# A two-block transformer kernel in fp32 halves: staged first loads, and a final norm summed block by block

### What is the reference?

```python
def first_block(x, meta_tokens, mix_norm_g, w_in, ...):
    h = concatenate([meta, x], axis=1)
    hn = rmsnorm(h, mix_norm_g)
    proj = hn @ w_in
    q_a, k_a, v_a, cq, ckv, k_pe = split(proj, IN_SPLITS)
    out_a = neighbourhood_attention(...)
    out_b = mla_attention(cq, ckv, k_pe, ...)
    h = h + concatenate([rmsnorm(out_a), rmsnorm(out_b)]) @ w_out
    h = h + conv_glu(rmsnorm(h, ffn_norm_g), w_gate, w_up, ...) 
    return h[:, N_META:]

def second_block(x, ..., norm_final):
    h = x
    h = h + hybrid_mixer(rms_norm(h, norm_mix), ...)
    h = h + swiglu(rms_norm(h, norm_ffn), w_gate, w_up, w_down)
    return rms_norm(h, norm_final)      # h / sqrt(mean(h^2) + eps) * g
```

### What does the change do?

The first loads are put in three batches with waits on `h` between them, a quarter of `h` ahead of its weights; the split of the first two weight chunks comes after the split of the first quarter of `h`; `x_ready` is now raised for every two blocks (8 times where it was 4), and the sums of squares raise `sq_used` instead. At the end the last two loops are unrolled; blocks 0 to 11 are multiplied by the final gain on ScalarE within the last product; the last four blocks are squared one by one, and TensorE adds the four squares and `ss` in PSUM; the scale by `rstd` is four VectorE operations of four blocks each, ScalarE putting the gain on the last four blocks after it has made `rstd`.

```diff
             sp.dma_start(vec[:], vecs).then_inc(vec_landed, 16)
-            for q in range(4):
-                load(q, q)
+            def load_h(q):
                 sp.dma_start(h[:, 4 * q:4 * q + 4, :], hT[:, 4 * q:4 * q + 4, :]).then_inc(h_landed[q], 16)
+
+            load_h(0)
+            load(0, 0)
+            sp.wait_ge(h_landed[0], 16)
+            load(1, 1)
+            load_h(1)
+            load(2, 2)
+            sp.wait_ge(h_landed[1], 16)
+            load_h(2)
+            load(3, 3)
+            load_h(3)
...
@@ scalar, start
-            high_parts(At(-AHEAD, 0), AHEAD)
             for q in range(4):
                 act.wait_ge(h_landed[q], 16)
-                if q:
-                    act.wait_ge(x_ready, q)
                 for b in range(4 * q, 4 * q + 4):
                     act.activation(xh[:, b, :], h[:, b, :], ACT.Copy, scale=vec[:, VEC["mix_g"] + b:VEC["mix_g"] + b + 1])\
                         .then_inc(xh_ready, 1)
+                if q == 0:
+                    high_part(At(-AHEAD, 0), 0)
+                    high_part(At(-AHEAD, 0), 1)
+                else:
+                    act.wait_ge(sq_used, q)
                 act.activation(quad_b[:, :, :], h[:, 4 * q:4 * q + 4, :], ACT.Square).then_inc(sq_ready, 1)
                 high_part(AT_CQ, 2 * q)
                 high_part(AT_CQ, 2 * q + 1)
@@ scalar, end
-            with act.Fori(0, 2) as i:
-                for k in range(2):
-                    residual(shifted(Turn(AT_DOWN2, i, 2 * CF, 2), k * CF, k), i * 8 + 4 * k, None, slice(META, L), None,
-                             CF)
-            inv_rms(rstd[:], aux[:, 3, 0:L], D, ss_sum, 7, rs_ready)
+            def times_final_g(b):
+                act.activation(h[:, b, META:L], h[:, b, META:L], ACT.Copy,
+                               scale=vec[:, VEC["final_g"] + b:VEC["final_g"] + b + 1]).then_inc(hg_ready, 1)
+
+            for k in range(3):
+                residual(AT_DOWN2.past(k * CF, k), 4 * k, None, slice(META, L), None, CF)
+                act.drain()
+                for b in range(4 * k, 4 * k + 4):
+                    times_final_g(b)
+            at = AT_DOWN2.past(3 * CF, 3)
+            high_parts(at, CF)
+            act.wait_ge(x_ready, 23)
+            for ob in range(4):
+                act.wait_ge(bank_free, groups_behind(at, 4, 4 + ob + 1))
+                act.activation(quad_b[:, ob, 0:SEQ], h[:, DB - 4 + ob, META:L], ACT.Square).then_inc(sq_ready, 1)
+            inv_rms(rstd[:, META:L], aux[:, 3, META:L], D, ss_sum, 7, rs_ready)
+            for b in range(DB - 4, DB):
+                times_final_g(b)
@@ vector, start
-            low_parts(At(-AHEAD, 0), AHEAD)
             dve.wait_ge(vec_landed, 16)
             for q in range(4):
                 for b in range(4 * q, 4 * q + 4):
                     dve.wait_ge(xh_ready, b + 1)
-                    dve.scalar_tensor_tensor(xl[:, b, :], h[:, b, :], vec[:, VEC["mix_g"] + b:VEC["mix_g"] + b + 1],
-                                             xh[:, b, :].bitcast(F32), ALU.mult, ALU.subtract)
+                    last = dve.scalar_tensor_tensor(xl[:, b, :], h[:, b, :],
+                                                    vec[:, VEC["mix_g"] + b:VEC["mix_g"] + b + 1],
+                                                    xh[:, b, :].bitcast(F32), ALU.mult, ALU.subtract)
+                    if b % 2:
+                        last.then_inc(x_ready, 1)
+                if q == 0:
+                    low_part(At(-AHEAD, 0), 0)
+                    low_part(At(-AHEAD, 0), 1)
                 dve.wait_ge(sq_ready, q + 1)
-                add_squares(L).then_inc(x_ready, 1)
+                add_squares(L).then_inc(sq_used, 1)
                 low_part(AT_CQ, 2 * q)
                 low_part(AT_CQ, 2 * q + 1)
@@ vector, end
-            with dve.Fori(0, 2) as i:
-                for k in range(2):
-                    residual(shifted(Turn(AT_DOWN2, i, 2 * CF, 2), k * CF, k), i * 8 + 4 * k, CF, None, slice(META, L),
-                             None, None, i * 2 + (17 + k))
+            for k in range(4):
+                residual(AT_DOWN2.past(k * CF, k), 4 * k, CF, None, slice(META, L), None, None, 17 + k if k < 3 else None)
             dve.wait_ge(rs_ready, 7)
-            for b in range(DB):
-                last = dve.scalar_tensor_tensor(h[:, b, META:L], h[:, b, META:L],
-                                                vec[:, VEC["final_g"] + b:VEC["final_g"] + b + 1], rstd[:, META:L],
-                                                ALU.mult, ALU.mult)
-                if b % 4 == 3:
-                    last.then_inc(out_ready, 1)
+            for q in range(4):
+                dve.wait_ge(hg_ready, 4 * q + 4)
+                hq = h[:, 4 * q:4 * q + 4, META:L]
+                dve.tensor_tensor(hq, hq, rstd[:, META:L].unsqueeze(1).to_broadcast([P, 4, SEQ]), ALU.mult)\
+                    .then_inc(out_ready, 1)
@@ tensor
             for j in range(CD):
-                if j % 2 == 0:
-                    pe.wait_ge(x_ready, j // 2 + 1)
+                pe.wait_ge(x_ready, j + 1)
                 chunk(AT_CQ, j, CD, x1(xh), x1(xl), L)
                 if j == CD - 2:
                     pe.wait_ge(consts_landed, NCONST)
-                    token_sums(x_ready, 4)
+                    token_sums(sq_used, 4)
...
             down(AT_DOWN2, 11)
-            token_sums(x_ready, 20)
+            pe.wait_ge(x_ready, 23)
+            pe.matmul(aux[:, 3, META:L], ones_s[:], ss[:, META:L], start=True, stop=False)
+            for ob in range(4):
+                pe.wait_ge(sq_ready, 20 + ob)
+                last = pe.matmul(aux[:, 3, META:L], ones_s[:], quad_b[:, ob, 0:SEQ], start=False, stop=ob == 3)
+            last.then_inc(ss_sum, 1)
```

More of the change, by code:

```diff
@@ L219, in build @@
         xh_ready = sem("xh_ready")
-        sq_ready = sem("sq_ready")
+        sq_ready, sq_used = sem("sq_ready"), sem("sq_used")
         x_ready = sem("x_ready")
@@ L236, in build @@
         m_sum, m_hi, m_ready = sem("m_sum"), sem("m_hi"), sem("m_ready")
-        out_ready, stored = sem("out_ready"), sem("stored")
+        hg_ready, out_ready, stored = sem("hg_ready"), sem("out_ready"), sem("stored")
         STEPS = ("sq", "sums", "rs", "qk", "vtp", "vt", "scores", "sx", "exp", "p", "pt", "ptc", "ptd", "pv", "out", "done")
@@ L1245, in down @@
                               waits={0: (act_ready, a0 + 10), CF - 2: (act_ready, a0 + 11)})
-            ffn(AT_FFN, Q0, META, NQ, 4)
+            ffn(AT_FFN, Q0, META, NQ, 8)
             down(AT_DOWN, 0)
-            norm_in_first_group(AT_IN2, x2(xh), x2(xl), SEQ, 8)
+            norm_in_first_group(AT_IN2, x2(xh), x2(xl), SEQ, 12)
             with pe.Fori(1, 6) as i:
@@ L1325, in _ @@
                       waits={j: (m_ready, j // 2 + 1) for j in range(0, CD, 2)})
-            ffn(AT_FFN2, 0, 0, SEQ, 12)
+            ffn(AT_FFN2, 0, 0, SEQ, 16)
             down(AT_DOWN2, 11)
-            token_sums(x_ready, 20)
+            pe.wait_ge(x_ready, 23)
[4 more added lines that the diff above has]
+            last.then_inc(ss_sum, 1)
 def _blocks(a, n):
```

### Where does the old version spend its time?

How to read it: one execution, slowest core, us unless ns; L and a number is a source line. 1 busy time by engine, 2 the same in 40 slices (tenths; PEclk the granted TensorE clock), 3 DMA queues, 4 the chain that set the end, 5 groups by cost and what they waited for, 6 DMA issues and landing times.

```text
span 2918.4 us, 59254 instructions
## 1 busy us (share of the span) xinstructions
PE 2834.0 (97%) x22990; PEld 2781.8 (95%) x22990; DVE 1654.1 (57%) x2128; ACT 1244.3 (43%) x1512; POOL 113.0 (4%) x133
## 2 busy tenths in 40 slices
PE   7999888999999999999999999999999999999997
PEld 7888768999999999999999999999999999999997
DVE  6455557666666654454555666555655555555444
ACT  5344444433444344443444555444443444334333
POOL 0000140000000000000000500000000000000000
PEclk9999989999999999999999999999999999999999
DMA  6543333555555555555555445555555555555545
GB/s 211 122 141 115 102 80 120 189 179 187 186 177 192 179 188 183 187 185 185 170 180 174 158 160 185 180 181 179 187 180 181 174 195 185 187 180 188 188 160 173
DMA packets 141121, 499.81 MB, mean 171 GB/s; under 512 B 17405, under 2 KB 19837, under 8 KB 141024
## 3 DMA queue, kind: packets, MB, share of 16 engines
q1 hardware_dynamic: 136912, 491.36, 50.5%
q0 software_dynamic: 4112, 7.02, 1.8%
HBM read 494.06 MB, written 4.19 MB: 171 GB/s over the span
## 4 chain that ended last, share of the span: by engine, by line
PE 91%; DVE 3%; ACT 2%; issue 1%; DMA 1%; DVEq 1%; ACTq 0%; SPq 0%
PE acc L1081 29%; PE acc L1083 29%; PE acc L1082 28%; PE aux L1123 1%; DVE wlo L672 1%; DMA raw<-in_wts 1%; ACT whi L400 1%; PE aux L1211 0%; PE aux L1114 0%; PE aux L1193 0%; PE aux L1191 0%; ACT sx L431 0%; PE aux L1185 0%; DVE small L743 0%; DVE sx L740 0%
## 5 line engine op out<-in xcount | busy, mean ns | idle before, releaser
L672 DVE TENSOR_TENSOR wlo<-raw,whi 128x1024 fp32r<-128x1024 f32 x926 | 1119.2, 1228 | 846.5 <-ACT whi L400 842.5
L1081 PE MATMUL acc<-xh,whi 128*128 128x256 f32 (+2 forms) x4976 | 1417.6, 285 | 24.4 <-DVE ss L699 15.3
L1083 PE MATMUL acc<-xh,wlo 128*128 128x256 f32 (+2 forms) x4976 | 1404.2, 282 | 0.0
L1082 PE MATMUL acc<-xl,whi 128*128 128x256 f32 (+2 forms) x4976 | 1401.1, 282 | 0.0
L400 ACT ACTIVATE whi<-raw 128x1024 fp32r<-128x1024 f32 x926 | 954.4, 1054 | 879.5 <-PE acc L1083 818.4
L1081 PEld LDWEIGHTS acc<-xh,whi 128*128 128x128 f32 x4976 | 939.9, 189 | 34.9 <-DVE ss L699 15.5
L1082 PEld LDWEIGHTS acc<-xl,whi 128*128 128x128 f32 x4976 | 937.0, 188 | 0.7
L1083 PEld LDWEIGHTS acc<-xh,wlo 128*128 128x128 f32 x4976 | 937.4, 188 | 0.0
L1081 PE MATMUL acc<-acth,whi 128*128 128x256 f32 x1408 | 396.4, 282 | 5.0 <-issue 5.0
L1082 PE MATMUL acc<-actl,whi 128*128 128x256 f32 x1408 | 396.4, 282 | 0.3 <-issue 0.3
L1083 PE MATMUL acc<-acth,wlo 128*128 128x256 f32 x1408 | 396.1, 281 | 0.0
(11 more groups left out here) (251 smaller groups left out, 2422.6 us busy)
## 6 DMA issues: line engine op xcount, KB each, us to landing
raw<-in_wts SPq DMA_DIRECT2D x928, 512.0 KB, 4.2
h<-in_hT SPq DMA_DIRECT2D x4, 544.0 KB, 9.0
distances<-quad_a POOLq DMA_DIRECT2D x1, 2048.0 KB, 46.5
bias<-distances POOLq DMA_DIRECT2D x16, 128.0 KB, 2.4
out_T<-h SPq DMA_DIRECT2D x4, 512.0 KB, 2.9
bias<-in_rp POOLq DMA_DIRECT2D x16, 64.0 KB, 3.5
bias<-in_rp POOLq DMA_DIRECT2D x8, 44.0 KB, 3.0
bias<-in_rp POOLq DMA_DIRECT2D x8, 42.0 KB, 2.7
```

Of the source, the lines that this page charges most:

```text
L672: dve.tensor_tensor(wlo[:, slot_of(at, j), :], raw[:, slot_of(at, j), :], whi[:, slot_of(at, j), :].bitcast(F32), ALU.subtract).then_inc(l ...
L1081: pe.matmul(dst, hi, x_hi(kt), start=kt == 0, stop=False)
L1082: pe.matmul(dst, hi, x_lo(kt), start=False, stop=False)
L1083: last = pe.matmul(dst, lo, x_hi(kt), start=False, stop=kt == chunks * per_chunk - 1)
```

### How fast was the old version?

| what | value |
|---|---|
| time, median of 3 | 2922.8 us (2919.65 to 2924.22) |
| the profiled execution's own time | 2920.09 us |
| its span in the trace | 2918.4 us |
| busy share: PE / DVE / ACT / POOL | 97% / 57% / 43% / 4% |
| chain that ended last, by engine | PE 91%, DVE 3%, ACT 2%, issue 1%, DMA 1% |
| PE busy in 0 to 20 us / 20 to 40 us | 4.68 us / 20.00 us |
| PE busy in 2880 to 2900 us / 2900 to 2920 us | 20.00 us / 3.83 us |
| granted PE clock over the run (share of full) | 0.987 |

### What happened to the run time?

The kernel needs nearly the same time, 0.24% less.

The changed kernel took 2916.14 us (median of 15, 2912.53 to 2921.15) against 2923.47 us (median of 15, 2919.65 to 2924.78): 7.3 us less between the medians; the ratio is 0.9976 with a 95% interval of 0.9969 to 0.9983, which is 5 to 9 us less. The profiled execution took 2915.17 us, its span 2913.5 us. The first group is the products of the first eight weight chunks with `h`.

The account below looks back on a forecast made before the run. TensorE, busy without a break from first to last product, was taken as the bound, leaving only the ends to save: 2922.8 - 5.0 (start) - 4.3 (tail) = 2913.5 us, 8 times in 10 between 2909 and 2918.5.

Parts of the forecast that it names:

- That only the two ends count: Whole kernel: TensorE is busy without a break between first and last product, so only time before and behind can be saved.
- First product 5.6 us sooner: Start: first quarter of h and first weights land by about 5.7, first product near 9.7 instead of 15.32 us.
- 0.6 us off: Start: fourth weight chunk, requested later, stands ahead of the second quarter's split; with VectorE's work this takes 0.6 us off.
- The batches as the source of the gain at the start: Start: h's first quarter, sharing the queue, is split from 10.36; with only it and one chunk in flight, about 5.7.
- Squares and sums 3.0 us: End: one block's square (0.4) and one matmul (0.7) replace four blocks' square, additions and matmul pair: about 3.0 us sooner.
- Scaling 1.5 us: End: the scale shrinks from 6.42 us to four operations, 4.9 us: 1.5 us saved.
- Stores take back 0.2 us: End: the output stores come closer together, which may take back 0.2 us.
- The way to slower: Start and tail: third batch some 8 us late, TensorE idles longer than it gained, tail stalls: 2925 us; slower 0.02.

### Why the time fell, and by less than forecast

The main cause: both ends of the kernel became shorter. In the profiled pair the first group of products (the first eight weight chunks with `h`) ended 2.6 us sooner, 41.86 to 39.22 us, and the way from the start of the last product to the end of the span took 12.4 us where it was 16.1, 3.7 us less. That is 6.3 us together, beside 7.3 measured (5 to 9). TensorE is busy for 97% of the span, and the change does not touch what lies between the ends.

The two parts are not equally firm. The tail took 12.4 to 12.5 us in all five traces that have the new end with all its stores, and 16.1 to 16.2 us in the two with the old end. The first group ended at 38.65, 39.22 and 43.29 us in three traces of the changed start, and at 41.86 and 42.55 us in two of the old start, so 2.6 us is the value of one pair of traces and not a firm size. With the start alone changed the kernel took 2920.14 us against 2925.07 (by the ratio 1.5 to 6.7 us less), with the end alone 2921.71 against 2922.49 (from 4.1 less to 1.2 more). Both intervals hold the traces' values; which end is worth more in time they leave open.

The forecast was 2913.5 us, a gain of 9.3: 5.0 at the start and 4.3 at the end. The time lies in its range of 2909 to 2918.5. In the traces both terms came out smaller, by 3.0 us together; that the measured gain is only 2.0 us short of the forecast lies within the noise, and is in part luck.

- **That only the two ends count:** right. From the end of the first group to the start of the last product the eight traces of this case, before, after and with parts of the change, took 2859.9 to 2865.9 us, with no order by which part was changed.
- **First product 5.6 us sooner:** right, 15.32 to 9.77 us.
- **"0.6 us off" for the fourth weight chunk, which is requested later:** this is the term that failed. In its place 2.9 us were lost, so the start gave 2.6 and not 5.0. ScalarE stood for that chunk until 17.17 us with the second quarter of `h` unsplit behind it, and TensorE waited 1.87 us, until 20.36, for that split. In four traces with this order of loads and splits the fourth chunk was in hand at 16.18, 16.55, 17.17 and 18.46 us, and the third chunk of products started 3.19, 3.19, 3.19 and 3.20 us behind it: the late chunk set the pace. With the second quarter's split put ahead of the fourth chunk the wait was gone, and the third chunk of products started at 18.04.
- **TensorE's clock, which the forecast left out:** the first 24 products took 5.54 us where they took 4.52 before, as more of them ran at the low level (0.227 us apart where 0.125 is the full rate). That is 1.0 us, but it did not set the pace. With TensorE kept busy by matmuls of zeros ahead of the first product, the first two chunks of products ended 2.3 us sooner and the third just waited longer, 3.59 us, with its products at half clock behind the wait; the group ended 0.8 us later.
- **The batches as the source of the gain at the start:** a misreading of the kernel before. The forecast put the late split of the first quarter of `h` (10.36 us) down to a queue shared with later chunks, and the gain to having less in flight. The trace of before has ScalarE standing until 9.39 us for the second weight chunk, which the program put first, and splitting `h` right behind it. With the loads in the old order and all else changed, `h` was split from 7.37 us and the first product started at 11.43, so 3.9 of the 5.55 us need no batches; the batches brought 1.7 us, and with them came the late fourth chunk. Without them nothing waited behind the first product, and the group ended 0.5 us sooner (one execution). The 3.9 us come from splitting `h` ahead of the weights together with waiting for pairs of blocks and not for a quarter with its sum of squares; what each of the two gives was not tested.
- **Squares and sums 3.0 us:** right in sum, 2.96, and by some luck in its parts. The square of one block took 0.42 (0.4 forecast), but from its end to the next step of ScalarE it took 1.28 us where one matmul of 0.7 was forecast; shorter steps ahead of the square gave 0.25 back, and the forecast's own terms add up to 3.2.
- **Scaling 1.5 us:** 1.79.
- **Stores take back 0.2 us:** mis-sized, it was 1.1. Four stores of about 1.5 us each were handed over every 1.16 us, so the last comes about 3 x 0.32 = 0.95 us late, an estimate from these two numbers; the wait for it grew from 2.5 to 3.6 us. With half the bytes the stores stood apart and the span ended 2.5 us behind the scaling and not 4.35. So the tail gave 3.7 and not 4.3.
- **The way to slower (a late fourth chunk that keeps the second quarter unsplit, and a tail that stalls):** the first half was real and too small to turn the time. In one execution with the start alone changed the wait was 3.45 us and the first group ended 1.4 us later than in the trace of before. The tail did not stall in any trace.

### What carries over to other kernels?

An earlier first product is worth what is left at the end of the group it starts: follow the next inputs too, above all those that an in-order engine stands for while ready work is queued behind. Here 5.55 us at the first product were 2.6 at the end of the group. When a row shows work starting late, look first at what its engine did just before: here it stood for something else that the program put first. Check loads that are held back for what they delay later. When the compute ahead of a row of stores gets faster than their bytes, the stores set the end.

### What did the runs show of the hardware?

- TensorE's clock at the start: successive products of 272 columns started 0.227 us apart at first, which is its level of 1.2 GHz (272 columns / 0.227 us), and 0.125 us apart later, at its level of 2.4 GHz. The profile's granted clock reads 1.00 for these first products (9.8 to 15.0 us), so at the start the level is read from the spacing; after a later fall the profile shows 0.50, with the same 0.227 us.
- The number of products with that wider spacing differed between executions: 13 and 24 with the old start, 23, 17 and 26 with the changed one. The Trainium skill, TensorE: Matmul & The Clock Gate, "Part 1: The HAM clock gate (the "warmup" mystery)", gives for the low level the columns over 1.2 GHz; an estimate from it for 272 columns is 226.7 ns, and the trace agrees. For the high level its rule (columns over 2.4 GHz and some 2.5 ns) gives an estimate of 116 ns, where this trace has 125, and the measurement decides.
- A wait of 1.87 us left the clock high here; after waits of 3.45 and 3.59 us the next products ran at half clock.
- The changed start is not the same in each execution: its third chunk of products began at 20.36, 21.66 and 19.37 us in three of them, after waits of 1.87, 3.45 and 0.75 us.
- Loads and stores had different rates: loads at the start of the kernel before ran at 407 to 449 GB/s (9.5 to 14.5 us), the last stores after the change at 309 to 387 GB/s.
